# Transposing the first two tiles on TensorE, narrower and wider sample products, and moved steps in a streaming-encoder layer

## The chip, the cores and the metric

The kernel runs on all 8 cores of one Trainium2 chip. Each core computes one prompt stream of 4096 rows and two sample streams of 16 rows; the cores do not exchange data. The metric is the device time in microseconds (us) of the slowest core. Engines are named as in the profile: PE is TensorE (PEld its weight loads), DVE is VectorE, ACT is ScalarE, POOL is GpSimd, SP is SyncE, whose instruction stream here only issues DMAs.

## What is computed

One encoder layer on rows of width 1024: a feed-forward block (F1), a mixer (M), a second feed-forward block (F2), each with a norm in front and behind and a residual.

```python
def swiglu(x, w_gate, w_up, w_down):            # 1024 -> 2816 -> 1024
    return (silu(x @ w_gate) * (x @ w_up)) @ w_down

def layer_forward(x, mixer, norm_g, f1_g, f1_u, f1_d, w_in, ln_g, ln_b,
                  w_ba, w_bg, w_o, f2_g, f2_u, f2_d):
    x = x + 0.5 * rms_norm(swiglu(rms_norm(x, norm_g[0]), f1_g, f1_u, f1_d), norm_g[1])
    h = rms_norm(x, norm_g[2])
    q, k, v, u, gv, ga, gb = split(h @ w_in)
    u = gelu(u)
    vn = layer_norm(gelu(gv), ln_g, ln_b)
    attn, gm, state = mixer(q, k, v, u, vn)     # window attention; spatial gating
    merged = sigmoid(ga) * (attn @ w_ba) + sigmoid(gb) * (gm @ w_bg)
    x = x + rms_norm(merged @ w_o, norm_g[3])
    x = x + 0.5 * rms_norm(swiglu(rms_norm(x, norm_g[4]), f2_g, f2_u, f2_d), norm_g[5])
    return x, state
```

x_prompt is (8, 4096, 1024), x_sample (16, 16, 1024), all float32 in memory; products run in bf16 here.

## The kernel before

**Stages.** The 4096 prompt rows of a core are 8 tiles of 512. The 32 sample rows are one more tile, the rider: it lies in 64 partitions or columns, stream 0 in 0 to 15 and stream 1 in 32 to 47, the rest being padding. `STAGES` is the list of stages k. Stages 0, 1 and 2 are F1 on two tiles each, a pair: tiles 0 and 1, 2 and 3, 4 and 5. Stage 3 (`LONE`) is F1 on tile 6 and the rider. Then mixers (M) alternate with feed-forward stages whose gate and up parts were computed inside the mixer (`star`); the last mixer and the last F2 carry the rider too. Stage 2 is called `CONST`, stage 4 `FIRST_M`, and stage 5, F1 of tile 7, `LAST_F1`.

**An F stage.** 11 steps j, each with a gate piece and an up piece of weights (i = 2j and 2j+1), each piece two groups of 8 products of 512 columns for each tile; the column blocks are numbered fc = 0 to 21. ACT takes silu of a gate bank, DVE multiplies it with the up bank into `act`. Then 11 down pieces (i = 22 to 32), first for one half of the output columns, then for the other. Gate and up banks are used in turn, so the product of fc waits for the evacuation of fc - 2. Evacuated halves of a pair go through ACT (squares) and DVE (`post_norm`), which may begin only when all transposes of the stage behind have landed (`hT_sem(k + 1, 1)`), since tile 1's rows wait for them in `post`.

**Weights.** A piece is 128 x 2048 bf16, and `ring` holds six. In stage 0 POOL's queue casts pieces of F1 from float32 in memory straight into the ring (`ring_cast`), and SP writes each back to `wsc`, from where later stages load it (`ring_next`). Piece i + 6 is fetched when the last product of piece i is done. The mixer's and F2's pieces are cast from memory to memory by POOL's queue (`convert_some`), a few in each step of stages 1 to 4 and 6.

**Activations.** The rows x of a tile are loaded; ACT squares and sums them (`squares_of`), DVE finds 1/rms (`prenorm_rstd`, `first_rstd`) and writes the normed rows in bf16 (`prenorm_out`, hb), and eight-block DMA transposes on SP's queue (`h_transpose`) make `hT` from them, one for 128 rows. For the next stage this lies inside the running one: `norm_at(k)` is the step j at which the squares begin, DVE follows two steps later, and `first` is the piece i of SP's list from which one transpose follows each piece. For stage 0 nothing hides it: x, squares, norms, transposes and then the first product stand one behind the other.

**Order.** Each engine's program is written out by hand and runs in order, so a wait of one instruction holds everything behind it. On SP's list an issue also blocks while its queue is full.

**What the steps touch.** `first_groups` (PE's first products), `down_wait` and the loop of `ffn` on PE, `rider_pair` and `fm_group` with `columns(hTs, 64)` (the rider's products: weights stationary, 64 columns moving), the lines with `[:tl.P, :]` (the rider's other products: 64 columns of the rider stationary, 512 or 256 weight columns moving), ACT's blocks `squares_of_x(LAST_F1)` and `squares_of_x(FIRST_M)` in stage 3, SP's `bias_tables` (which moves the bias table `skew`, 2 MB in rows of 1 KB from memory to memory), and POOL's `convert_some(4)` behind the steps of the first mixer, ahead of its merges.

## Time and profile before

| | |
|---|---|
| runs | median 3089.17 us of 3 (3029.7 to 3365.81) |
| profiled execution | 3043.26 us |
| its span, slowest core (6) | 3041.4 us, of 3021.1 to 3041.4 on the eight |
| granted TensorE clock, mean | 0.991 to 0.992 on all cores |
| PE, DVE, ACT, POOL busy | 96%, 45%, 32%, 9% of the span |
| PE's share of the chain that ended last | 83%, DMA 7%, SP's queue 4% |

The time is the device's for the whole program, the span runs from a core's first instruction to its last. Busy is the share of the span in which the engine had an instruction in work; a product counts from its start to its end, and neighbours overlap, so the time that one costs is read from start to start. An idle gap of an engine is shown with what released the instruction behind it.

### The profile page before, as it was taken

How to read it: one execution, taken by the hardware profiler on the slowest of the kernel's cores; microseconds unless marked ns; L12 is line 12 of the kernel's file. 1: busy time of each engine (PE TensorE's matmuls, PEld its weight loads, DVE VectorE, ACT ScalarE, POOL GpSimd, SP SyncE). 2: the span in 40 equal slices, each digit the busy share in tenths (PEclk: the TensorE clock that was granted, in tenths of full speed). 3: DMA queues.
4: the chain of work that ended last, by engine and by line, in shares of the span. 5: the costliest groups of instructions: out<-in, count | busy, mean ns of one | idle time of the engine just before them, and what ended most of it. 6: DMA issues, size and time to landing. Idle time of an engine off the chain costs nothing.

```text
span 3041.4 us, 47483 instructions; the slowest of 8 cores (3021.1 to 3041.4 us)
## 1 busy us (share of the span) xinstructions
PE 2908.0 (96%) x15349; PEld 1361.6 (45%) x15652; DVE 1379.1 (45%) x2451; ACT 975.5 (32%) x2509; POOL 288.2 (9%) x406
## 2 busy tenths in 40 slices
PE   4999997999899989999999999999999999999997
PEld 1444443444444434444444444444444444444453
DVE  2222221321325653654564575475475366456522
ACT  2201211121215414523532542541551452353221
POOL 1110120100001110110101101101001011020100
PEclk9999999999999999999999999999999999999999
DMA  9997998998997999998778778778877967867762
GB/s 227 174 197 168 240 161 162 210 176 166 231 242 211 215 219 291 208 224 260 205 181 268 226 183 246 249 183 233 262 179 217 279 181 216 235 154 182 208 197 91
DMA packets 523424, 635.33 MB, mean 209 GB/s; under 512 B 313696, under 2 KB 399312, under 8 KB 523056
## 3 DMA queue, kind: packets, MB, share of 16 engines
q1 hardware_dynamic: 421664, 580.11, 70.6%
q0 software_dynamic: 101520, 52.17, 15.3%
q8 instruction: 132, 2.16, 0.3%
q14 instruction: 108, 0.88, 0.1%
HBM read 548.23 MB, written 104.78 MB: 215 GB/s over the span
## 4 chain that ended last, share of the span: by engine, by line
PE 83%; DMA 7%; SPq 4%; issue 2%; DVE 2%; ACT 1%; DVEq 0%; ACTq 0%; POOL 0%; POOLq 0%
PE ps L642 50%; PE ps L714 19%; PE ps L872 4%; PE ps L1034 3%; PE ps L991 3%; DMA ring<-wsc 3%; SPq L1829 2%; PE ps L766 2%; DMA x<-xp 1%; DMA hbuf<-area 1%; PE ps L787 1%; DMA x1d<-x 1%; SPq L1894 1%; ACT area L1152 1%; DMA ring<-f1g 0%
## 5 line engine op out<-in xcount | busy, mean ns | idle before, releaser
L642 PE MATMUL ps<-hT,ring 128*128 128x512 bf16 x7208 | 1643.4, 380 | 54.7 <-DMA hT<-hbuf 21.7
L642 PEld LDWEIGHTS ps<-hT,ring 128*128 128x128 bf16 x7392 | 709.7, 98 | 875.4 <-issue 62.4
L714 PE MATMUL ps<-ring,area 128*128 128x512 bf16 (+1 forms) x2843 | 637.8, 382 | 33.8 <-DVE post L1342 16.0
L714 PEld LDWEIGHTS ps<-ring,area 128*128 128x128 bf16 (+1 forms) x2904 | 282.3, 99 | 387.0 <-issue 62.2
L1104 ACT ACTIVATE junk<-ps 128x512 bf16<-128x512 f32 (+1 forms) x198 | 117.1, 599 | 863.6 <-PE ps L714 527.1
L1398 DVE TENSOR_TENSOR area<-ps,sgt 128x512 bf16<-128x512 f32 x220 | 126.7, 595 | 428.3 <-PE ps L642 409.9
L1152 ACT ACTIVATE area<-sgt,nm 128x256 bf16<-128x256 f32 (+1 forms) x512 | 251.2, 493 | 107.0 <-DVE nm L1481 103.3
L1133 ACT ACTIVATE sgt<-ps 128x512 f32<-128x512 f32 x220 | 109.8, 521 | 469.1 <-PE ps L642 437.4
L1342 DVE TENSOR_TENSOR post<-ps,gpoF 128x512 f32<-128x512 f32 x104 | 67.9, 687 | 414.2 <-ACT junk L1104 364.4
L1476 DVE TENSOR_TENSOR sgt<-ps,x 128x1024 f32<-128x1024 f32 (+1 forms) x128 | 154.1, 1204 | 183.9 <-PE ps L766 183.9
L642 PE MATMUL ps<-area,ring 128*128 128x512 bf16 x841 | 195.2, 381 | 1.2
L1599 DVE SCALAR_TENSOR_TENSOR post<-post,ps 128x512 f32<-128x512 f32 x176 | 120.6, 686 | 161.6 <-ACT post L1251 161.1
L1251 ACT ACTIVATE post<-ps 128x512 f32<-128x512 f32 x176 | 104.3, 592 | 224.9 <-PE ps L642 219.8
L1481 DVE TENSOR_REDUCE nm<-sgt 128x4 f32<-128x1028 f32 (+1 forms) x128 | 154.5, 1207 | 13.5 <-DVE sgt L1476 0.5
L1608 DVE SCALAR_TENSOR_TENSOR area<-post,ps 128x512 bf16<-128x512 f32 x176 | 117.9, 683 | 47.1 <-PE ps L642 46.9
L1357 DVE SCALAR_TENSOR_TENSOR x<-post,rpost,x 128x1024 f32<-128x1024 f32 x80 | 98.4, 1280 | 74.0 <-DMA x<-x2d 61.4
L642 PEld LDWEIGHTS ps<-area,ring 128*128 128x128 bf16 x864 | 84.0, 98 | 100.7 <-issue 2.8
L1719 POOL TENSOR_TENSOR dsk<-nm,sink 128x8 f32<-128x8 f32 x64 | 12.7, 199 | 1227.0 <-DVE nm L1481 1227.0
L1086 ACT ACTIVATE junk<-x 128x1024 bf16<-128x1024 f32 x96 | 100.9, 1051 | 81.7 <-DVE x L1357 46.8
L1034 PE MATMUL ps<-ring,area 128*128 128x512 bf16 x502 | 111.5, 379 | 2.4 <-DMA ring<-wsc 1.8
L991 PE MATMUL ps<-area,ring 128*128 128x512 bf16 x503 | 111.7, 379 | 0.8 <-DMA area<-obuf 0.3
L872 PE MATMUL ps<-ring,hT 128*128 128x512 bf16 x496 | 110.3, 379 | 0.9 <-issue 0.2
(168 smaller groups left out, 1838.1 us busy)
## 6 DMA issues: line engine op xcount, KB each, us to landing
ring<-wsc SPq DMA_DIRECT2D x660, 512.0 KB, 5.0
x<-x1d SPq DMA_DIRECT2D x16, 2048.0 KB, 10.8
x<-xp SPq DMA_DIRECT2D x14, 2048.0 KB, 18.2
wsc<-ring SPq DMA_DIRECT2D x33, 512.0 KB, 11.8
x2d<-x SPq DMA_DIRECT2D x32, 512.0 KB, 6.8
yp<-x SPq DMA_DIRECT2D x32, 512.0 KB, 4.8
x1d<-x SPq DMA_DIRECT2D x28, 512.0 KB, 14.0
x<-x2d SPq DMA_DIRECT2D x7, 2048.0 KB, 14.0
```

The lines of the kernel that those rows point to most:

```text
L642: ins = e.matmul(out=out, lhsT=ring[:, slot, kc * 256 + lc * 128:kc * 256 + (lc + 1) * 128], rhs=rhs_of(kc), start=(kc == 0), stop=(kc == 7))
L714: ins = e.matmul(out=down_bank(k, i, half, tt)[:tl.P, :], lhsT=act[:, fc, tt * 128:tt * 128 + tl.P], rhs=ring[:, sd, at + n * 512:at + (n ...
L872: ins = e.matmul(out=out, lhsT=hT[:, kc, tt * 128:(tt + 1) * 128], rhs=ring[:, slot, kcl * 512:(kcl + 1) * 512], start=(kc == 0), stop=(kc ...
L991: ins = e.matmul(out=bank(k, 1, c % 4), lhsT=ring[:, slot, kc * 256 + (c % 2) * 128:kc * 256 + (c % 2 + 1) * 128], rhs=AT[:, kc, :], start ...
L1034: ins = e.matmul(out=down_bank(k, i, half, tt)[:tl.P, :], lhsT=m[:, kc, tt * 128:tt * 128 + tl.P], rhs=ring[:, slot, kcl * 512:(kcl + 1) * ...
L1104: e.activation(out=out[:tl.P, :], in_=down_bank(k, i, half, tt)[:tl.P, :], func=AF.Square, accum_out=pss[:tl.P, half, c:c + 1]).then_inc(S ...
L1152: ins = e.activation(out=Pb[:, g % 2, h4 * 256 + lo:(h4 + 1) * 256], in_=negS[:, g % 2, h4, lo:256], func=AF.Exp, scale=-1.0, bias=nm[:, u ...
L1398: e.tensor_tensor(out=act_of(k, i)[:, fc, 0:tl.NC], in0=gate_bank(k, i, fc, 1)[:, 0:tl.NC], in1=sgt[:, 2 * i + fc % 2, 0:tl.NC], op=ALU.mu ...
L1476: e.tensor_tensor(out=negS[:, g % 2, :, lo:256].rearrange("p (c h) x -> p c h x", c=2), in0=pair.rearrange("p (c h x) -> p c h x", c=2, h= ...
L1481: e.tensor_reduce(out=nm[:, u, 4 * p:4 * p + 4], in_=negS[:, g % 2, :, lo:257], axis=mybir.AxisListType.X, op=ALU.min).then_inc(S["ttr"], ...
L1599: e.scalar_tensor_tensor(out=t2b[:, i % 4, :], in0=t2b[:, i % 4, :], scalar=1.0, in1=rot_bank(k, (kind, i)), op0=ALU.add, op1=ALU.mult).th ...
L1608: e.scalar_tensor_tensor(out=actx[:, i, :], in0=t2b[:, i % 4, :], scalar=0.5, in1=rot_bank(k, (kind, i)), op0=ALU.mult, op1=ALU.mult).then ...
```

## The change

Seven edits.

1. PE turns tiles 0 and 1: 32 products of 128 columns a tile with an identity matrix moving (`turn_rows`), into eight banks; ACT copies the even blocks into `hT`, DVE the odd ones. Tile 0's first four pieces (0 to 3) come before tile 1's transposes and its first four. The eight DMA transposes of stage 0 go. Tile 1's rows are loaded in four DMAs, and SP loads stage 1's rows behind piece 4, not 1.
2. The rider's products with stationary weights move 32 columns instead of 64 (`real`), in F1, F2, u, Q, ga, gb and the gating branch.
3. The rider's products with a stationary rider take 128 columns instead of 64, the upper 64 being the next block or padding, so that the output has 128 partitions, of which 64 are read. `act` of the rider is zeroed once in each stage for it.
4. `norm_at` becomes 5, 6, 6 for stages 0, 1, 2, and SP issues the transposes of stages 1 and 2 from piece 18 on, two behind each piece; those of stage 0 begin at 17, singly.
5. The table `skew` is moved from piece 16 to piece 27 of stage 2.
6. In stage 3 the squares of the next tiles are taken one at a time, between the silus of fc 12 to 15 and 18 to 21, instead of four in a block.
7. The four casts ahead of the first mixer's merges go into its value steps 4 to 7.

```diff
-        self.P, self.NC, self.ntt = (64, 64, 1) if self.sample else (128, TT, 4)
+        self.P, self.NC, self.ntt = (64, 32, 1) if self.sample else (128, TT, 4)
...
-    return {0: 4, 1: 7, 2: 7}.get(k, 99)
+    return {0: 5, 1: 6, 2: 6}.get(k, 99)
...
+            def real(src):
+                return lambda kc: src[:, kc, :].rearrange("p (s x) -> p s x", s=2)[:, :, 0:16]
...
+            def turn_rows(i):
+
+                for r0 in ((0,) if i == 0 else (0, 4)):
+                    chunks = range(r0, 8 if i == 0 else r0 + 4)
+                    for tt in range(4):
+                        w.wait_ge("hb", 0, i, tt)
+                        for c in chunks:
+                            if tt == 0 and i == 0 and c == 0:
+                                w.wait_ge("setup", "ident")
+                            if tt == 0 and i == 0 and c == 7:
+                                w.wait_ge("tst")
+                            if tt == 0 and r0:
+                                w.wait_ge("hTv" if c % 2 else "hTa", i, c - 4)
+                            ins = e.matmul(out=turn_bank(i, c)[:, tt * 128:(tt + 1) * 128], lhsT=hb_of(0, i, tt)[:, c * 128:(c + 1) * 128],
+                                           rhs=ident[:, :], start=True, stop=True)
+                            if tt == 3:
+                                ins.then_inc(S["tpe"], up("tpe", i, c))
...
                 for i in range(2):
-                    hT_ready(0, i)
-                    if i:
-                        w.wait_ge("ld", "tst")
-                    for kind in range(2):
-                        n, slot = slot_of(0, kind)
+                    turn_rows(i)
+                    for piece in range(4):
+                        j, kind = piece // 2, piece % 2
+                        n, slot = slot_of(0, piece)
...
+                            for kc in range(8):
+                                if piece == 0 and lc == 0:
+                                    w.wait_ge("hTv" if kc % 2 else "hTa", i, 4 if i and kc == 0 else kc)
...
-                                ins = e.matmul(out=down_bank(k, i, half, tt)[:tl.P, :],
-                                                   lhsT=act[:, fc, tt * 128:tt * 128 + tl.P],
+                                    ins = e.matmul(out=down_bank(k, i, half, tt),
+                                                   lhsT=actsp[:, fc * 64:fc * 64 + 128] if tl.sample else act[:, fc, tt * 128:tt * 128 + 128],
...
-                                ins = e.matmul(out=a3[0:64, :], lhsT=hTs[:, kc, 0:64], rhs=ring[:, slot, kcl * 512:(kcl + 1) * 512],
+                                ins = e.matmul(out=a3, lhsT=hTsp[:, kc * 64:kc * 64 + 128], rhs=ring[:, slot, kcl * 512:(kcl + 1) * 512],
...
-                        rider_pair(a3, AT_U, "u", c // 2, columns(hTs, 64), 64)
+                        rider_pair(a3, AT_U, "u", c // 2, real(hTs), 32)
...
+                if k == 0:
+                    for i in range(2):
+                        for c in range(0, 8, 2):
+                            w.wait_ge("tpe", i, c)
+                            e.copy(out=hT_of(0, i)[:, c, :], in_=turn_bank(i, c)).then_inc(S["hTa"], up("hTa", i, c))
+                        for fc in range(4):
+                            silu(0, i, fc)
                 for j in range(11):
-                    if k == LONE and j == 6:
-                        squares_of_x(LAST_F1)
-                    if k == LONE and j == 10:
-                        squares_of_x(FIRST_M)
                     for fc in (2 * j, 2 * j + 1):
+                        if k == LONE and 12 <= fc < 16:
+                            squares_of(LAST_F1, 0, fc - 12)
...
+                if k == 1:
+                    w.wait_ge("tpe", i, 7)
+                elif k:
...
+            def turned(i, chunks):
+                for c in chunks:
+                    w.wait_ge("tpe", i, c)
+                    e.tensor_copy(out=hT_of(0, i)[:, c, :], in_=turn_bank(i, c)).then_inc(S["hTv"], up("hTv", i, c))
...
-            for i in range(2):
-                first_rstd(i)
-                for tt in range(4):
-                    prenorm_out(0, i, tt)
...
+            first_rstd(0)
+            for tt in range(4):
+                prenorm_out(0, 0, tt)
+            turned(0, (1, 3, 5, 7))
+            first_rstd(1)
+            for tt in range(4):
+                prenorm_out(0, 1, tt)
+                if tt < 2:
+                    gated(0, 0, tt)
+            for fc in range(2, 4):
+                gated(0, 0, fc)
+            turned(1, (1, 3, 5, 7))
...
-                            convert_some(1)
-                if k == FIRST_M:
-                    convert_some(4)
+                            convert_some(2 if k == FIRST_M and i >= 4 else 1)
...
-            w.wait_ge("xl1", "pre", 0)
+            w.wait_ge("xr3", 0)
             for i in range(2, NSLOT):
                 ring_cast(i)
...
-                elif (k, i) == (CONST, 16):
+                elif (k, i) == (CONST, 27):
...
-                first = {0: 14, 1: 19, 2: 19, 3: 24}.get(k, 0)
+                first = {0: 17, 1: 18, 2: 18, 3: 24}.get(k, 0)
+                at_once = 2 if k in (1, 2) else 1
...
-                    if 0 <= i - first < len(ahead):
-                        h_transpose(k + 1, *ahead[i - first])
+                    if i >= first:
+                        for sub in ahead[at_once * (i - first):at_once * (i - first + 1)]:
+                            h_transpose(k + 1, *sub)
```

PE's first products. `ident` is the identity, `hbuf` and `post` hold the normed rows of tiles 0 and 1, L677 is a transpose, L698 a product of `first_groups`. Before:

```order
L651 MATMUL ps<-tab 16x384
L642 MATMUL ps<-hT,ring 128x512 x704
```

Now:

```order
L661 MATMUL ps<-tab 16x384
L677 MATMUL ps<-ident,hbuf 128x128 x32
L698 MATMUL ps<-hT,ring 128x512 x64
L677 MATMUL ps<-ident,post 128x128 x32
L698 MATMUL ps<-hT,ring 128x512 x64
L649 MATMUL ps<-hT,ring 128x512 x576
```

The 704 gate and up products of stage 0 are the same in number, but tile 0 has 64 before tile 1 has one.

ACT at the start: L1086 (now L1124) are squares, L1165 copies into `hT`, L1133 (now L1151) silu. Before:

```order
L1086 ACTIVATE junk,ssx<-x 128x1024 x8
L1133 ACTIVATE sgt<-ps 128x512 x16
```

Now:

```order
L1124 ACTIVATE junk,ssx<-x 128x1024 x4
L1322 ACTIVATE tab<-ps 16x384
L1124 ACTIVATE junk,ssx<-x 128x1024 x4
L1165 CAST hT<-ps 128x512 x4
L1151 ACTIVATE sgt<-ps 128x512 x4
L1165 CAST hT<-ps 128x512 x4
```

ACT's copies of tile 0 stand behind the squares of tile 1.

SP in stage 1, from the load of tile 5's rows to the end of the transposes (L1849, now L1930, loads a piece). Before:

```order
L1807 DMA x<-xp 128x4x1024
L1849 DMA ring<-wsc 128x2048 x8
L1829 DMA_TRANSPOSE hT<-hbuf 128x8x128
L1849 DMA ring<-wsc 128x2048
L1829 DMA_TRANSPOSE hT<-hbuf 128x8x128
L1849 DMA ring<-wsc 128x2048
L1829 DMA_TRANSPOSE hT<-hbuf 128x8x128
L1849 DMA ring<-wsc 128x2048
L1829 DMA_TRANSPOSE hT<-hbuf 128x8x128
L1849 DMA ring<-wsc 128x2048
L1829 DMA_TRANSPOSE hT<-post 128x8x128
```

Now:

```order
L1888 DMA x<-xp 128x4x1024
L1930 DMA ring<-wsc 128x2048 x7
L1910 DMA_TRANSPOSE hT<-hbuf 128x8x128 x2
L1930 DMA ring<-wsc 128x2048
L1910 DMA_TRANSPOSE hT<-hbuf 128x8x128 x2
L1930 DMA ring<-wsc 128x2048
L1910 DMA_TRANSPOSE hT<-post 128x8x128 x2
L1930 DMA ring<-wsc 128x2048
L1910 DMA_TRANSPOSE hT<-post 128x8x128 x2
```

Before, three more transposes of `post` follow, one behind each further piece; now the eighth stands behind the fourth piece.

## Rows read from the trace of the kernel before

**Rows 1.** The page's first part: engine, busy us, share of the span, instructions.
```profile
PE 2908.0 (96%) x15349; PEld 1361.6 (45%) x15652; DVE 1379.1 (45%) x2451; ACT 975.5 (32%) x2509; POOL 288.2 (9%) x406
```

**Rows 2.** Timeline of PE: start us, busy us, what, [idle before and its releaser].
```profile
40.89 8.81 PE L642 MATMUL ps<-hT,ring 128*128 128x512 bf16 x32 [21.74 <-DMA hT<-hbuf]
50.79 62.32 PE L642 MATMUL ps<-hT,ring 128*128 128x512 bf16 x282 [1.09 <-DMA hT<-post]
115.22 35.09 PE L642 MATMUL ps<-hT,ring 128*128 128x512 bf16 x151 [2.10 <-DMA ring<-f1g]
...
481.91 39.55 PE L714 MATMUL ps<-ring,area 128*128 128x512 bf16 x172 [15.98 <-DVE post L1342]
684.97 65.31 PE L714 MATMUL ps<-ring,area 128*128 128x512 bf16 x286 [4.87 <-DMA ring<-wsc]
821.04 3.19 PE L642 MATMUL ps<-hT,ring 128*128 128x512 bf16 x7 [9.63 <-ACT sgt L1133]
...
1124.03 41.03 PE L714 MATMUL ps<-ring,area 128*128 128x512 bf16 x172 [5.81 <-DMA ring<-wsc]
```

**Rows 3.** Busy us by stretch: PE, PEld, DVE, ACT, POOL, then granted clock, DMA share, GB/s.
```profile
482.00:487.00 5.00, 4.95 (x17) 1.86 (x18) 3.95 (x7) 0.00 (x0) 0.00 (x0) 0.72 0.00 0
685.00:690.00 5.00, 5.00 (x13) 1.78 (x14) 0.00 (x0) 0.00 (x0) 0.00 (x0) 0.54 0.79 93
```

**Rows 4.** Timelines of DVE and ACT at the start.
```profile
17.66 4.87 DVE L1328 SCALAR_TENSOR_TENSOR hbuf<-x,rpre,gpre 128x1024 bf16<-128x1024 f32 x4 [0.19 <-DVE rpre L1305]
...
30.03 1.06 ACT L1086 ACTIVATE junk<-x 128x1024 bf16<-128x1024 f32 x1
```

**Rows 5.** DMA issues of 0 to 3 us and of 26.5 to 28 us: KB, us to landing.
```profile
ring<-f1u POOLq DMA_DIRECT2D x1, 512.0 KB, 28.0
...
ring<-f1u POOLq DMA_DIRECT2D x1, 512.0 KB, 12.8
```

**Rows 6.** Timeline of PE in the last mixer: products of 128 columns.
```profile
2621.86 1.95 PE L839 MATMUL ps<-ring,hT 128*128 128x128 bf16 x32
2623.65 0.40 PE L642 MATMUL ps<-hTs,ring 128*128 128x64 bf16 x8
```

**Rows 7.** The same, later: products of the rider between those of the tile.
```profile
2804.65 0.63 PE L642 MATMUL ps<-x,ring 128*128 128x64 bf16 x16
2805.11 3.62 PE L642 MATMUL ps<-area,ring 128*128 128x512 bf16 x16
2808.57 0.63 PE L642 MATMUL ps<-x,ring 128*128 128x64 bf16 x16
...
2822.92 0.56 PE L642 MATMUL ps<-x,ring 128*128 128x32 bf16 x16
2823.32 1.02 PE L991 MATMUL ps<-area,ring 128*128 128x512 bf16 x4
...
2835.88 1.05 PE L1034 MATMUL ps<-ring,x 128*64 128x512 bf16 x4
...
2840.42 1.05 PE L1034 MATMUL ps<-ring,x 128*64 128x512 bf16 x4
```

**Rows 8.** PE's groups by shape: busy us, mean ns, idle before.
```profile
L714 PE MATMUL ps<-ring,area 128*64 128x512 bf16 x88 | 23.5, 386 | 0.0
```

**Rows 9.** Chain of waits, stage 1's last transpose: start us, us, what.
```profile
466.29 14.62 DMA hT<-post
```

**Rows 10.** Timeline of SP's queue in stage 2, and that DMA's us to landing.
```profile
639.36 0.68 SPq L1857 DMA_DIRECT2D skew<-tsc  x1
...
skew<-tsc SPq DMA_DIRECT2D x1, 2048.0 KB, 43.8
```

**Rows 11.** Timeline of ACT in stages 1 and 3: squares that waited for their rows.
```profile
381.24 1.06 ACT L1086 ACTIVATE junk<-x 128x1024 bf16<-128x1024 f32 x1 [0.89 <-DMA x<-xp]
...
815.17 1.06 ACT L1086 ACTIVATE junk<-x 128x1024 bf16<-128x1024 f32 x1 [14.88 <-DMA x<-xp]
```

**Rows 12.** Timeline of POOL's queue behind the first mixer's steps.
```profile
1062.41 2.40 POOL L1684 DMA_DIRECT2D wsc<-f2d  x3
```

More of the change, by code:

```diff
@@ L663, in first_groups @@
                         name = "up" if kind else "gate"
-                        for fc in range(2):
-                            fm_group(gate_bank(0, i, fc, kind), slot, fc, columns(hT_of(0, i), TT)).then_inc(
-                                S[name], up(name, 0, i, fc))
+                        for lc in range(2):
+                            fc = 2 * j + lc
+                            if j:
+                                w.wait_ge("act" if kind else "silu", 0, i, fc - 2)
+                            for kc in range(8):
+                                if piece == 0 and lc == 0:
+                                    w.wait_ge("hTv" if kc % 2 else "hTa", i, 4 if i and kc == 0 else kc)
+                                ins = e.matmul(out=gate_bank(0, i, fc, kind), lhsT=ring[:, slot, kc * 256 + lc * 128:kc * 256 + (lc + 1) * 128],
+                                               rhs=hT_of(0, i)[:, kc, :], start=(kc == 0), stop=(kc == 7))
+                            ins.then_inc(S[name], up(name, 0, i, fc))
@@ L1074, in x_ready @@
                     w.wait_ge("xd", made_by(k), 0, tt)
-                elif k == 0 and not i:
-                    w.wait_ge("xq%d" % tt, 0)
+                elif k == 0:
+                    w.wait_ge(("xr%d" if i else "xq%d") % tt, 0)
                 else:
@@ L1106, in post_squares, with silu @@
                             marks.value[("sqo", k, i, half, tt)] = marks.value[("sqo", "junk", q)]
-            def silu_temp(k, i, fc):
-                tl = STAGES[k].tiles[i]
-                return sgt[:, 2 * i + fc % 2, 0:tl.NC]
+            def silu(k, i, fc):
+                n = STAGES[k].tiles[i].NC
+                w.wait_ge("gate", k, i, fc)
+                if fc >= 2:
+                    w.wait_ge("act", k, i, fc - 2)
+                e.activation(out=sgt[:, 2 * i + fc % 2, 0:n], in_=gate_bank(k, i, fc, 0)[:, 0:n],
+                             func=AF.Silu).then_inc(S["silu"], up("silu", k, i, fc))
             def ffn(k):
@@ L1407, in ffn @@
                                     prenorm_out(k + 1, i, tt)
-                    if k == LONE and 7 <= j < 9:
-                        for tt in (2 * j - 14, 2 * j - 13):
+                    if k == LONE and 8 <= j < 10:
+                        for tt in (2 * j - 16, 2 * j - 15):
                             prenorm_out(LAST_F1, 0, tt)
+                    if st.rider and j == 1:
+                        e.memset(actsp[:, 1408:1472], 0.0).then_inc(S["pad"], up("pad", k))
                     if k == 0 and j == 8:
```

130 lines of the change are left out of this document (78 added, 52 removed).

## The prediction

> **What bounds the kernel now.** I read four views. The page comes first: PE is busy 96% of the span [rows 1], so only two things can shorten the run, fewer or shorter products, and PE's idle gaps. PE's timeline then gives the gaps with their releasers [rows 2]. Nearly all lie in the first 1124 us, and the large ones have four causes: DMA transposes (to 40.89, before 481.91), a late piece of weights (115.22, 684.97, 1124.03), and ACT (821.04). The granted clock says what a gap costs beyond itself [rows 3]. The timelines of the releasing engines and the times to landing say whether the change removes the cause or only renames it [rows 4, 5, 9 to 12]. A product of 512 columns costs 3.46 / 16 = 0.216 us from start to start [rows 7], a piece of a pair 32 x 0.216 = 6.91 us. The last engine at work in every stage is PE, so a gap removed there is taken off the end.
>
> **The start.** Before, tile 0's normed rows are ready at 17.66 + 4.87 = 22.5, and the first product starts at 40.89 [rows 2, 4]: 18.4 us are transposes and the queue ahead of them. The first 32 products take 8.81 us, where 6.91 would do: 1.9 us more, as 1.2 GHz instead of 2.4 costs for the first of them. Tile 1's 32 start at 50.79 and both tiles have done pieces 0 to 3 at 50.79 + 6.91 + 13.82 = 71.5.
>
> Now: PE needs for 32 transposes 1.79 us, 56 ns each from start to start, by the 128-column products [rows 6]; most run while the rows are made, so the banks are full at about 23.5. But ACT's copies stand behind the squares of tile 1, which end at 30.03 + 1.25 = 31.3 before. There they ran one behind the other since all of tile 1's rows landed together at 30.03 - 3 x 1.24 = 26.3; in four loads three of them are done earlier, and the last ends about 27.5. Four copies of some 0.6 us follow (no such copy is in the trace; silu of the same bank takes 0.6 us), so products begin at 28.2. Weights: piece 1 was issued at 2.65 and landed 28.0 us later, at 30.7 [rows 5]; it is needed at 28.2 + 1.9 + 3.5 = 33.6, so it is in time. Piece 3 was issued at 27.6 and landed 12.8 later, at 40.4 [rows 5], beside transposes that are gone; it is needed at 40.4 too. Tile 0 thus ends its four pieces at 28.2 + 1.9 + 13.8 = 43.9. The turn to tile 1 is not hidden: two rounds of 16 transposes (0.9 us each) and of two copies on each engine (1.2 us each), less some overlap, some 3.9 us. Its rows are ready by then: 1/rms from 31.4, four norms of 1.2 us, two multiplies between, 38 to 41. Then 13.8 us: both tiles are through at 61.6. **Gain 9.9 us.** Bounds: 4 (copies wait for 31.3, piece 3 is 3 us late), 12 (copies at once).
>
> By the Trainium skill's page "TensorE: Matmul & The Clock Gate", Part 4, a PE transpose took about 275 ns in one kernel and does not help to raise the clock. Taken for these 64, that would be 17.6 us instead of 3.6; no row here shows a transpose, these are ordinary products with the identity, and I go by rows 6.
>
> **The wait before 115.22.** The 2.10 us are a cast that was late because write-backs stood behind SP's late constants, and those behind the loads of stage 1's rows. These loads now come after them, and the transposes are off the queue. The casts are needed 10 us earlier, the constants are issued some 14 us earlier. I take the gap and the slow products behind it (about 1.7 us) as gone: **3.8 us**; bounds 3.8 and -4.
>
> **Narrow products.** 64 columns cost 0.46 / 16 = 28.9 ns, 32 columns 0.40 / 16 = 25.0 ns [rows 7]. There are 352 in each of two F stages and 64 for each of u, Q, ga, gb and the gating branch: 1024 x 3.9 ns = **4.0 us**; bounds 3 and 5. Halving the columns does not halve the cost.
>
> **Wide stationary operand.** 16 products of the tile and 4 of the rider take 2840.42 - 2835.88 = 4.54 us; 20 at 0.216 are 4.32 [rows 7]. The 64-wide operand thus costs 0.22 / 4 = 55 ns more for each product. There are 88 of them in the F stages [rows 8], 32 of 512 columns in the last mixer and 8 of 256: 128 x 55 ns = **7.0 us**; bounds 5 and 8. The zeroing and the wait for one more block of `act` are hidden: DVE is idle between its products, and the next block is written a step earlier than the down products begin, save at the last, where nothing further is waited for.
>
> **Stage 1's transposes.** The 15.98 us before 481.91 are `post_norm` waiting for the eighth transpose, which starts at 466.29 and takes 14.62 [rows 2, 9]. Two for each piece from piece 18 put it behind piece 21, which ends at 428. Four may block SP for some 9 us each at worst, so it lands by 428 + 36 = 464; the first evacuation is due at 466. The gap goes, and with it the slow products: 0.28 x 5 = 1.4 us [rows 3]. **17.4 us.** What is late next are tile 5's rows: they landed at 381.2, when ACT had waited 0.89 us for them [rows 11]; now ACT asks 13.8 us earlier, at 367, and holds silu of fc 14 to 384. PE needs that at 386.5, so it just fits. Bounds 11 (six us of a wait there) and 18. The pieces queued behind the pairs of transposes have a lead of five pieces, 34 us.
>
> **The table.** `skew` was issued at 639.36 and landed 43.8 us later, at 683.2; the piece that PE lacked came at 684.97 [rows 2, 10]. Moved to piece 27 it has the casts of stage 2 mostly behind it and no transposes after it. Behind it stand tile 4's rows (for the residual at about 750) and stage 3's pieces 1 and later, needed from 753. I take the gap and its 0.46 x 5 = 2.3 us of slow products as gone [rows 3]: **7.2 us**; bounds 8 and -8 (the gap comes back at stage 3's start, with 4 us more).
>
> **Stage 3's squares.** ACT waits 14.88 us for tile 7's rows, to 815.17, then does four squares, and PE starts at 821.04 [rows 2, 11]. The load is issued where it was. One square instead of four stands ahead of silu: 3 x 1.25 = **3.7 us**, the rest of the gap and its slow products stay. Bounds 0 and 12 (rows earlier).
>
> **The merges.** Four casts stood behind the first mixer's steps, three of them issued at 1062.41 [rows 12]; PE then lacked a piece for 5.81 us before 1124.03 [rows 2]. Three go 15 to 40 us earlier, one or two stay. Half the gap, **3 us**; bounds -3 (earlier casts slow the transposes of P instead) and 8.
>
> Sum: 9.9 + 3.8 + 4.0 + 7.0 + 17.4 + 7.2 + 3.7 + 3 = 56.0 us. From the profiled execution's 3043.3 us that leaves **2987 us**, 1.8% less. This execution lies 46 us under the median of the runs shown and 14 above their lowest, so the sum is against a quick one. About 2% (61 us, 2982 us) is what a measurement can tell from no change.
>
> **Rivals.**
> A. More goes: at the start of stage 3 the rows come earlier too, and the merges' gap closes whole. For it: both are DMA waits, and traffic has gone from the queue. Against: x1d's stores ahead of that load are unchanged. 12 us more: 2975. Chance 0.22.
> B. Moved waits: the table holds stage 3's pieces and tile 4's rows as it held stage 2's (43.8 us to landing [rows 10]), and ACT is late in stage 1. 7.2 + 8 + 6 less: 3008. Against: the casts beside it are fewer. Chance 0.14.
> C. The start pays little: each transpose waits for the one before to end. 32 products last 1.95 us with 1.79 from first start to the next group's [rows 6], so one alone lasts 1.95 - 31 x 0.056 = 0.21 us, and 64 of them 13.6 instead of 3.6: 10 us less, 2997. Against: rows 6 load new weights every time and still pipeline. Chance 0.05. The Trainium skill's page on TensorE named above would have it so, with its 275 ns.
> D. The narrow and wide products change nothing, PE being paced by weight loads: 11 us less, 2998. Rows 7 speak against it. Chance 0.05.
> E. Slower than before: stage 0 becomes bound by casts. Slots 0 to 3 are now held until tile 1 has used them, and casts 6 to 9 are issued within 10 us. If a cast came every 9.5 us instead of the 6.91 that PE takes, the 27 casts left would cost 27 x 2.6 = 70 us, 3057. It decides at 6.91 us a cast; in the profile PE waited only once, 2.10 us, in all of stage 0 [rows 2]. Chance 0.03.
> The forecast itself has 0.51.
>
> **How the numbers follow.** The forecast's own spread is about 15 us each way, so some 0.35 of its 0.51 lie under 2982, 0.18; with A whole that is 0.40, and a little of the rest, 0.41 for faster by over 2%. Slower by over 2% needs E at more than its price and gets 0.02. Within 2%: 0.57. The range: all lower bounds together (19 us gained) give 3024, all upper ones (76) 2967; both at once are unlikely, but one run differs from another by 14 to 46 us as told, which only adds above. I take 2962 to 3032.
>
> **What would show it.** Right: the first 512-column product at 28 to 30 us, the 129th at 47 to 49; no gap near 113, 466 or 680 on the old scale; 25 ns between the rider's narrow products and 0.216 us between its wide ones; a gap of about 6 us left in stage 3, released by ACT. Wrong: PE waiting on `ring<-f1g` or `ring<-f1u` again and again in stage 0; a wait for `ring<-wsc` or for DVE's residual at stage 3's start; ACT waiting over 16 us in stage 1 with a gap of PE behind it; 128-column products at over 0.1 us each.

## The result, and the profile after

The changed kernel takes 0.989 of the time of before (95% interval 0.987 to 0.992), about 32 us less: 3002 us where before takes 3034. 3002 us lies inside the forecast range and on the right side, but 15 us above the 2987 us I forecast, and the profiled execution, 3036.72 us, lies above the range. Of the 56.0 us in my sum little more than half arrived.

The spans and granted clocks of three cores in the profiled execution; the other five have 2990.2 to 3000.2 us at 0.993 or 0.994:

```profile
core 2: 3021.8 us, clock 0.983
core 3: 3035.2 us, clock 0.981
...
core 6: 2997.3 us, clock 0.994
```

Cores 2 and 3 had a lower granted clock in this one execution, and the page is that of core 3. I leave both out and read core 6, whose rows stand before the prediction, and the median of the other cores. PE on the page of after:

```profile
PE 2952.4 (97%) x15716; PEld 1374.6 (45%) x15716; DVE 1387.5 (46%) x2463; ACT 977.9 (32%) x2518; POOL 288.7 (10%) x407
```

**PE's timeline on core 6**, the start (L677 are the transposes, L698 the first products, both as in [rows 2] with the idle time and its releaser at the end):

```profile
18.70 2.10 PE L677 MATMUL ps<-ident,hbuf 128*128 128x128 bf16 x16 [1.71 <-DVE hbuf L1383]
...
25.71 8.49 PE L698 MATMUL ps<-hT,ring 128*128 128x512 bf16 x31 [2.52 <-ACT hT L1165]
35.40 3.61 PE L698 MATMUL ps<-hT,ring 128*128 128x512 bf16 x16 [1.20 <-DMA ring<-f1g]
40.16 3.61 PE L698 MATMUL ps<-hT,ring 128*128 128x512 bf16 x16 [1.15 <-DMA ring<-f1u]
43.61 1.06 PE L677 MATMUL ps<-ident,post 128*128 128x128 bf16 x16
45.32 1.66 PE L677 MATMUL ps<-ident,post 128*128 128x128 bf16 x16 [0.65 <-ACT hT L1165]
47.85 13.76 PE L698 MATMUL ps<-hT,ring 128*128 128x512 bf16 x62 [0.87 <-DVE hT L1450]
```

Products begin 2.5 us earlier than forecast, wait 1.20 and 1.15 us for the casts of pieces 2 and 3, and both tiles are through at 47.85 + 13.76 = 61.6. The gaps that are left in the first 1130 us:

```profile
453.39 39.31 PE L752 MATMUL ps<-ring,area 128*128 128x512 bf16 x173 [1.48 <-DVE post L1397]
...
778.02 1.89 PE L649 MATMUL ps<-hT,ring 128*128 128x512 bf16 x8 [3.38 <-ACT sgt L1151]
...
804.32 3.57 PE L649 MATMUL ps<-hT,ring 128*128 128x512 bf16 x8 [10.04 <-DMA ring<-wsc]
...
1011.97 0.59 PE L825 MATMUL ps<-Vaug,hbuf 128*128 128x64 bf16 x8 [3.74 <-DMA hbuf<-area]
...
1026.80 3.61 PE L649 MATMUL ps<-hT,ring 128*128 128x512 bf16 x16 [3.10 <-DVE post L1672]
...
1050.23 0.59 PE L825 MATMUL ps<-Vaug,hbuf 128*128 128x64 bf16 x8 [7.15 <-DMA hbuf<-area]
```

Against [rows 2]: the 15.98 us in stage 1 are 1.48, the 4.87 in stage 2 and the 5.81 at stage 5 are gone, but the 9.63 us for ACT in stage 3 have become 3.38 for ACT and 10.04 for weights. The first mixer waits for the transposes of P, the exponentials of its attention (`hbuf<-area`), where core 6 before had one such gap of 2.90 us.

**The time by step.** A PE that waits for nothing shows the same length on every core, so I cut each core's span at the starts of the first and the last down product of each stage. "Gate and up" is from the last down product behind to the first of the stage, a "block" the down products. Us; the medians are over the undisturbed cores.

| step | before, core 6 | after, core 6 | gained | medians, before and after | gained | forecast |
|---|---|---|---|---|---|---|
| start to stage 0's block | 199.8 | 185.8 | 14.0 | 197.4, 187.2 | 10.2 | 13.7 |
| stage 1, block | 93.3 | 78.6 | 14.7 | 93.3, 76.3 | 17.0 | 17.4 |
| stage 2, block | 82.9 | 75.8 | 7.1 | 83.1, 75.8 | 7.3 | 7.2 |
| stage 3, gate and up | 100.6 | 102.2 | -1.6 | 99.0, 100.1 | -1.1 | 5.1 |
| stage 3, block | 50.9 | 48.6 | 2.3 | 50.9, 48.6 | 2.3 | 2.4 |
| first mixer, to stage 5's block | 216.3 | 223.6 | -7.3 | 214.9, 219.6 | -4.7 | 3 (with the two below) |
| stage 5, block | 40.6 | 37.8 | 2.8 | 39.4, 37.8 | 1.6 | |
| next mixer, to stage 7's block | 210.1 | 205.3 | 4.8 | 204.8, 206.9 | -2.1 | |
| behind stage 7's block, to the last down product | 1613.9 | 1606.7 | 7.2 | 1614.7, 1607.2 | 7.5 | 7.2 |

The steps left out (stage 0's block of 75.8, stage 1's and 2's gate and up part of 152.2, stage 7's block of 37.8, and the last 15.0 behind the last down product) are equal. The forecast column is my terms dealt out over the places where they act; it sums to 56.0, core 6 to 44.0, the medians to 38.0.

### The profile page after: what moved, and what is told of

Same layout as the page of the kernel before. It is cut to its first block, busy times and chain, and to the rows that moved or that the text cites. A ratio compares the mean times of both kernels' runs of the same rounds, so it can differ in the third digit from the quotient of the medians.

```text
span 3035.2 us, 47968 instructions; the slowest of 8 cores (2990.2 to 3035.2 us)
## 1 busy us (share of the span) xinstructions
PE 2952.4 (97%) x15716; PEld 1374.6 (45%) x15716; DVE 1387.5 (46%) x2463; ACT 977.9 (32%) x2518; POOL 288.7 (10%) x407
## 4 chain that ended last, share of the span: by engine, by line
PE 88%; DMA 5%; SPq 2%; issue 1%; DVE 1%; ACT 1%; DVEq 0%; POOL 0%; ACTq 0%; POOLq 0%
PE ps L649 54%; PE ps L752 19%; PE ps L1071 4%; PE ps L910 4%; PE ps L1029 4%; SPq L1910 2%; DMA hbuf<-area 2%; PE ps L804 2%; DMA x1d<-x 1%; PE ps L825 1%; ACT area L1199 1%; PE ps L698 1%; DMA x<-xp 1%; DMA ring<-wsc 1%; DMA ring<-f1u 1%
## 5 line engine op out<-in xcount | busy, mean ns | idle before, releaser
L649 PEld LDWEIGHTS ps<-hT,ring 128*128 128x128 bf16 x7264 | 700.5, 98 | 848.9 <-issue 81.6
L752 PE MATMUL ps<-ring,area 128*128 128x512 bf16 x2904 | 641.8, 384 | 3.6 <-DVE post L1397 1.9
L752 PEld LDWEIGHTS ps<-ring,area 128*128 128x128 bf16 x2904 | 286.2, 99 | 356.4 <-issue 42.4
L1151 ACT ACTIVATE sgt<-ps 128x512 f32<-128x512 f32 x220 | 108.4, 515 | 430.1 <-PE ps L649 407.0
L1124 ACT ACTIVATE junk<-x 128x1024 bf16<-128x1024 f32 x96 | 101.0, 1052 | 97.6 <-DVE x L1412 46.6
L1071 PE MATMUL ps<-ring,area 128*128 128x512 bf16 x512 | 112.3, 379 | 0.0
## 6 DMA issues: line engine op xcount, KB each, us to landing
x<-xp SPq DMA_DIRECT2D x13, 2048.0 KB, 18.4
```

What stands on the lines that cost most here:

```text
L649: ins = e.matmul(out=out, lhsT=ring[:, slot, kc * 256 + lc * 128:kc * 256 + (lc + 1) * 128], rhs=rhs_of(kc), start=(kc == 0), stop=(kc == 7))
L752: ins = e.matmul(out=down_bank(k, i, half, tt), lhsT=actsp[:, fc * 64:fc * 64 + 128] if tl.sample else act[:, fc, tt * 128:tt * 128 + 128] ...
L1071: ins = e.matmul(out=down_bank(k, i, half, tt), lhsT=mTsp[:, kc * 64:kc * 64 + 128] if i else mT[:, kc, tt * 128:tt * 128 + 128], rhs=ring ...
```

## The experiments

Two theories stood against each other for the missing 12 to 18 us. **T, transfers:** in stage 3 and in the first mixer the DMA engines are full, and a wait taken away there comes back as a wait for the next transfer. **Q, queue:** SP's waits for stores and the order on its queue set the gaps, whatever the volume. For the mixer the matching pair was **M** (the casts slow P's transposes) and a shift of all its transfers. All kernels start from the changed kernel, and the numbers are medians over cores unless a core is named. Where no ratio is given, a kernel was read from one execution of its own, core by core. Edits 3, 5, 6 and 7 were undone one at a time; edits 1, 2 and 4 were not, and what they are worth is read from the steps above.

**Edit 5 undone** (`(CONST, 27)` back to `(CONST, 16)`).

> The changed kernel with edit 5 undone: the table is moved at piece 16 of stage 2 again. Read on cores at a clock of 0.99: the down block of stage 2 (75.8 us in the changed kernel, 83 before) and the gate and up part of stage 3 (98.6 to 102.3 us, where 22 pieces at 3.86 us would be 85). Theory T (transfers): from 735 us on the DMA engines are full (share 0.95 to 1.1 in each stretch of 10 us) until stage 3's last gap is over, so each removed wait comes back as another, for weights; the 2 MB moved at 687 are part of that load, so without them stage 3's part is 3 to 6 us shorter, while stage 2's block is 5 to 7 us longer; the whole within 3 us of the changed kernel. Theory Q (queue): stage 3's gaps come from the order on SP's queue (SP waits for stores at pieces 7 and 11 and issues 4 MB of rows together), whatever the volume; then stage 3's part stays at 98 to 102 us and the whole is 5 to 7 us longer.

Stage 2's block took 85.7 us and stage 3's part 99.8. So the move is worth 9.9 us beside the other edits, more than my 7.2, and it took nothing from stage 3. Theory T in the form that any 2 MB less help stage 3 missed, and the 98 to 102 us of Q came. In the changed kernel the table is issued at 686.67 and landed 25.3 us later, at 712, instead of after 43.8 [rows 10], so it was out of the way before stage 3. PE in stage 2 of the kernel with edit 5 undone, core 6:

```profile
651.84 13.97 PE L752 MATMUL ps<-ring,area 128*128 128x512 bf16 x64 [2.66 <-DMA ring<-wsc]
...
678.86 49.97 PE L752 MATMUL ps<-ring,area 128*128 128x512 bf16 x224 [5.80 <-DMA ring<-wsc]
```

**Edit 7 undone.**

```diff
-                            convert_some(2 if k == FIRST_M and i >= 4 else 1)
+                            convert_some(1)
+                if k == FIRST_M:
+                    convert_some(4)
```

> The changed kernel with edit 7 undone: one cast in each of the first mixer's value steps 1 to 7, four ahead of the merges. Theory M: the doubled casts in value steps 4 to 7 slow the transposes of P, so PE waits for them (7 to 9 us in one gap at 1041 to 1051 and 2 to 4 us before, on each core); with the edit undone the gap of 7 to 9 us falls to under 2, the 5.8 us for a piece of weights before the merges' end come back in part, and the span from stage 3's last down product to stage 5's first (223.6 us on core 6, 217 to 220 on others) falls by 3 to 7 us. Rival: the gaps stem from the mixer having moved 30 us ahead of its other transfers (rows, stores), and the casts are innocent; then the 7 to 9 us stay and the wait for weights comes on top: 3 to 6 us longer.

The mixer's part is 215.3 us instead of 219.6, stage 5's block 39.4 instead of 37.8, the next mixer's part 205.8 instead of 206.9: together 3.8 us less, almost what the three took before (460.5 against 459.1). PE on core 6:

```profile
1034.02 0.39 PE L825 MATMUL ps<-Vaug,hbuf 128*128 128x64 bf16 x8 [1.39 <-DMA hbuf<-area]
1064.18 13.97 PE L1071 MATMUL ps<-ring,area 128*128 128x512 bf16 x64 [1.95 <-DMA ring<-wsc]
1084.92 40.81 PE L752 MATMUL ps<-ring,area 128*128 128x512 bf16 x176 [6.77 <-DMA ring<-wsc]
```

The wait for P falls from 7.15 to 1.39 us, that for weights is back. Theory M holds for the longest of these waits: edit 7 traded the one for the other and lost by it.

**Edit 6 undone** (the squares in two blocks of four, and DVE's norms and SP's transposes one step earlier, which edit 6 had moved along).

> The changed kernel with edit 6 undone: in stage 3 the squares stand in two blocks of four again, DVE's and SP's steps one earlier. Theory T (transfers): the time is set by what the DMA engines must move, so the wait for ACT grows to some 6 to 9 us and the wait for weights at about 800 us shrinks by as much: stage 3's gate and up part stays within 2 us of 98.6 to 102.3. Rival S: the squares in a block cost what I forecast, 3.7 us or more: the part is 3 to 6 us longer.

96.3 us against 100.1: shorter than T allows (96.6), and the opposite of S. In this part edit 6 did not gain 3.7 us, it cost 3.8; with the down block behind it the stage takes 145.7 us instead of 148.7.

**No casts in stage 3.**

```diff
-                    convert_some({1: 2, 2: 1 if j % 4 == 3 else 2, 3: j % 2}[k])
+                    convert_some({1: 2, 2: 1 if j % 4 == 3 else 2, 3: 0}[k])
...
+                if k == FIRST_M:
+                    convert_some(2)
                 w.wait_ge("ugelu", k, 0, 7)
+                if k == FIRST_M:
+                    convert_some(3)
```

> The changed kernel without the five casts of stage 3; the first mixer issues them ahead of its middle steps (two behind its zeroing of P, three behind the last gelu of u), the rest as in the changed kernel. Theory T (transfers): the casts took about a fifth of what the DMA engines did in stage 3; without them its gate and up part falls from 98.6 to 102.3 us to 88 to 92, the whole by 7 to 10 us less what the mixer loses to five casts more (0 to 5): 2988 to 3000 on an undisturbed core becomes 2983 to 2993. Theory Q (queue): the part stays at 96 to 100 us, as SP's waits for stores stand where they stood.

Stage 3's gate and up part is 85.0 us on all eight cores, the 22 pieces at PE's own pace, with SP's waits for stores where they were. That rules out Q and goes beyond the 88 to 92 us that T promised. The share of the 16 engines by queue, 735 to 835 us, core 6, first the changed kernel (q1 is SP's, q0 POOL's):

```profile
q1 hardware_dynamic: 10162, 23.21, 82.1%
q0 software_dynamic: 4492, 2.26, 24.0%
...
ring<-wsc SPq DMA_DIRECT2D x21, 512.0 KB, 12.3
```

And without the casts:

```profile
q1 hardware_dynamic: 13864, 25.92, 90.3%
...
ring<-wsc SPq DMA_DIRECT2D x25, 512.0 KB, 7.7
```

Columns are packets, MB and share; in the issues KB and median us to landing. The casts took a quarter of the engines' time for a tenth of the bytes, counted as written. A packet of theirs is 503 bytes and takes 0.240 x 1600 / 4492 = 0.085 us, a packet of SP's 2284 bytes and 0.129 us: per byte three times as dear. The mixer, which got five casts more, took 225.6 us, 6.0 more where I expected 0 to 5; the median span is 2986.3 instead of 2994.3.

**Edit 3 undone** (outputs `[:tl.P, :]` and 64-wide stationary operands again).

> The changed kernel with edit 3 undone: the rider's 64 rows are a 64-wide stationary operand again. By the forecast each of the 128 products gains 55 ns from the wide operand: stage 3's down block goes from 48.6 back to 50.9 us, and what follows the first mixers (1607.2 us from the down block of stage 7 on, 1614.7 before) to 1611.8; the whole 7 us longer. Rival: PE's weight loads set the pace in either form, and the gain seen there comes from the 32-column products; then 48.6 and 1607 stay.

50.9 and 1611.4 us: 2.3 + 4.2 = 6.5 us for the 128 products, 51 ns each. PE in the last mixer, four wide products between two rows, first the changed kernel, then this one:

```profile
2797.18 1.03 PE L1071 MATMUL ps<-ring,x 128*128 128x512 bf16 x4
2798.05 3.62 PE L1071 MATMUL ps<-ring,area 128*128 128x512 bf16 x16
2801.50 1.03 PE L1071 MATMUL ps<-ring,x 128*128 128x512 bf16 x4
```

```profile
2791.10 1.05 PE L1071 MATMUL ps<-ring,x 128*64 128x512 bf16 x4
2792.08 3.63 PE L1071 MATMUL ps<-ring,area 128*128 128x512 bf16 x16
2795.64 1.05 PE L1071 MATMUL ps<-ring,x 128*64 128x512 bf16 x4
```

4.32 us for 20 products against 4.54, as [rows 7] had it. What is left of the 7.5 us behind stage 7, 3.3, I put down to the 32-column products, whose sum has 2.6 there; edit 2 was not undone by itself.

**Where edit 6 loses.** Three kernels ask this. In the first only the second tile's squares are a block again, at fc 20.

> The changed kernel, but in stage 3 the second tile's four squares (those of the first mixer's tile) stand in one block at fc 20 again, where they stood before; the first tile's stay single at fc 12 to 15. Theory L: what edit 6 lost is that ACT now asks for the second tile's rows at fc 18, two column blocks or 7.7 us earlier than at fc 20, and holds silu there until they land; then stage 3's gate and up part is that of the kernel with both blocks, 95 to 98 us (the changed kernel: median 100.1). Rival P: it is lost at the first tile's squares, in SP's and DVE's steps moved by one; then it stays at 99 to 101 us.

99.4 us, as rival P had it: it is not the second tile. In the second the residual's 2 MB go behind piece 22:

```diff
-                    elif k == LONE and i == 15:
+                    elif k == LONE and i == 22:
                         x_load(k, 0, "res")
```

> The changed kernel, but in stage 3 the load of tile 6's rows for the residual (2 MB into area) is issued behind piece 22, not 15; nothing needs it before the mixer. Theory R (order within the full DMA engines): with single squares PE runs on 3.8 us earlier behind the first rows, SP issues this load 3.7 us earlier, and the pieces of weights that PE wants next stand behind it; issued later, it is out of their way, and stage 3's gate and up part falls from 100.1 (median core) to 92 to 96 us, at most 8 less (2 MB at 250 GB/s). Theory T alone (volume up to the last gap): the same 2 MB are still moved in the same stage, but behind the last gap, so it too gives up to 8 us. Rival: the gap is that of SP's waits for stores at pieces 7 and 11; then the part stays at 98 to 101 us.

99.1 us: nothing, within the spread of the cores, and R and T alone both missed. The 2 MB stand behind the pieces that are late, not ahead. What does stand ahead shows on POOL's and SP's queues. Core 6 of the changed kernel, then of the one with blocks:

```profile
780.52 0.83 POOL L1764 DMA_DIRECT2D wsc<-f2g  x1 [18.11 <-PE ps L649]
...
783.95 0.37 SPq L1888 DMA_DIRECT2D x<-x1d  x1
...
x<-x1d SPq DMA_DIRECT2D x1, 2048.0 KB, 18.4
ring<-wsc SPq DMA_DIRECT2D x4, 512.0 KB, 20.3
```

```profile
787.16 0.37 SPq L1887 DMA_DIRECT2D x<-x1d  x1
...
790.01 0.84 POOL L1763 DMA_DIRECT2D wsc<-f2g  x1 [24.62 <-PE ps L649]
...
x<-x1d SPq DMA_DIRECT2D x1, 2048.0 KB, 12.4
ring<-wsc SPq DMA_DIRECT2D x2, 512.0 KB, 14.9
```

And core 6 of the kernel before:

```profile
823.29 0.37 SPq L1807 DMA_DIRECT2D x<-x1d  x1
...
824.85 0.83 POOL L1684 DMA_DIRECT2D wsc<-f2g  x1 [25.94 <-PE ps L642]
...
x<-x1d SPq DMA_DIRECT2D x1, 2048.0 KB, 12.1
```

The cast is tied to PE's progress (the gate of fc 14), the rows to the stores. Let go earlier by the single square, PE sends the cast ahead of the rows, and these and the pieces behind them need 5 to 6 us more to land. Counted from stage 2's last down product, the rows of core 6 are issued at 63.7 and 63.9 us in these two kernels and land at 82.1 and 76.3.

It is the same on the other cores. Before, the rows go 0.4 to 2.6 us ahead of the cast on all eight and need 9.6 to 13.6 us; in the changed kernel the cast goes 0.9 to 4.3 us ahead on all eight, and they need 14.8 to 18.4. In the kernel with blocks the rows are ahead on six cores, which take 95.0 to 97.7 us for the part, and the cast is ahead by 0.4 us on two, which take the longest, 98.0 and 99.0.

The third kernel keeps the single squares and moves this cast one step:

```diff
-                    convert_some({1: 2, 2: 1 if j % 4 == 3 else 2, 3: j % 2}[k])
+                    convert_some({1: 2, 2: 1 if j % 4 == 3 else 2, 3: j in (1, 3, 5, 8, 9)}[k])
```

> The changed kernel, but stage 3's fourth cast goes with step 8 instead of 7 (steps 1, 3, 5, 8, 9); the five casts stay in the stage. On all six undisturbed cores of the changed kernel this cast was issued 0.9 to 4.3 us ahead of the second tile's rows and of the four pieces behind them; with the squares in blocks PE is held longer and it came up to 3 us after them, or within 0.4. Theory K: that is what edit 6 costs: PE, let go earlier by the single squares, lets POOL put a cast ahead of the rows and pieces that PE is about to lack; with the cast a step later the stage's gate and up part is 95 to 97.5 us (blocks 96.3, changed kernel 100.1, both medians). Rival: the place of one cast is indifferent while the DMA engines are full, and the part stays at 99 to 101 us.

97.0 us (92.9 to 98.7), within theory K's 95 to 97.5. The rows took 10.1 us to landing on core 6, 9.5 to 11.1 on all:

```profile
791.56 0.37 SPq L1888 DMA_DIRECT2D x<-x1d  x1
...
798.41 0.83 POOL L1764 DMA_DIRECT2D wsc<-f2g  x1 [32.39 <-PE ps L649]
...
x<-x1d SPq DMA_DIRECT2D x1, 2048.0 KB, 10.1
ring<-wsc SPq DMA_DIRECT2D x3, 512.0 KB, 12.9
```

The place of one cast thus carries 3.1 of edit 6's 3.8 us. Its median is made of cores that lie up to 6 us apart, and on four of them the down block behind takes 50.3 us instead of 48.6; for the whole stage the cast gives 2.2 (146.5 us) of 3.0. The rest stays unexplained. The whole kernel did not get shorter, 2996.5 us on the median core, as stage 1's block took 79.8 us in this execution and not 76.3.

**The start.**

```diff
-            w.wait_ge("xr3", 0)
+            w.wait_ge("xr1", 0)
             for i in range(2, NSLOT):
```

> The changed kernel, but at the start POOL's casts of pieces 2 to 5 wait for the second of tile 1's four row loads, not the fourth. In the changed kernel PE waited 0.4 to 3.3 us for pieces 2 and 3 on the cores read, so the start gained 10.2 us on the median core where the forecast had 13.7. Theory W: earlier casts end that wait, and the time to stage 0's first down product falls from 187.2 (median) to 184 to 186 us. Rival X: the casts then take the DMA engines from tile 1's rows, whose squares stand ahead of ACT's copies of tile 0; the first product moves from 25.9 to 27 or later and the total stays at 187 or more.

186.7 us against 187.2, the first product at 26.4 against 25.9: nothing either way, and W and X both missed. PE still waits for piece 3 (`ring<-f1u`) on six cores, 0.46 to 2.25 us. On core 6 the casts were issued 4.1 us earlier, and PE started on piece 3 no sooner (42.53 against 40.16); why they land when they do stays open.

**The casts spread over the whole run.**

```diff
+            convert_some(2)                        # behind stage 0's last ring cast
...
-                    convert_some({1: 2, 2: 1 if j % 4 == 3 else 2, 3: j % 2}[k])
+                    convert_some({1: 2, 2: 1 if j % 4 == 3 else 2, 3: 0}[k])
+                if k < LONE:
+                    w.wait_ge(hT_sem(k + 1, 1), k + 1, 1)
+                    convert_some(2)
...
-                            convert_some(2 if k == FIRST_M and i >= 4 else 1)
+                            convert_some(1)
+                if k == FIRST_M + 2:
+                    convert_some(1)
...
+                if k == FIRST_M:
+                    convert_some(2)                # behind the merges
```

> The changed kernel with the casts at other places: two behind stage 0's last ring cast, two each when the last transpose of stages 1 and 2 has landed, none in stage 3, one in each of the first mixer's value steps 1 to 7, two behind its merges, and one more behind the next mixer's steps. Theory T (transfers): the casts cost nothing where the DMA engines have room (share 0.2 to 0.7 at 215 to 245, 475 to 495 and 665 to 690 us), so stage 3's gate and up part is 85 us as without its casts, the span from its last down product to stage 5's first 213 to 216 us instead of 219.6, stage 5's wait for weights (1.6 us) is gone: an undisturbed core takes 2970 to 2978 us, against 2993 for the median core of the changed kernel. Rival Q: each cast added in stages 0 to 2 delays the write-backs, rows or transposes there by as much; those stages grow by 5 us or more and the whole stays at 2985 or above.

The ratio to before is 0.982 (0.978 to 0.986), the median core 2966.7 us where I expected 2970 to 2978. Stage 3's part is 85.0, the mixer's 207.5, stage 5's block 37.8. Two cores pay in stage 1's gate and up part (158.8 and 155.1 instead of 152.2), the first of them here:

```profile
293.92 3.57 PE L649 MATMUL ps<-hT,ring 128*128 128x512 bf16 x8 [3.74 <-DMA ring<-wsc]
```

The next kernel took the casts out of the mixer's value steps altogether.

> As the kernel with the casts spread, but none in the first mixer's value steps: three behind stage 0, three each behind stages 1 and 2, two at the mixer's start, three behind its merges, the rest behind the next mixer's steps. Theory M: the transposes of P wait for nothing but the casts beside them, so the span from stage 3's last down product to stage 5's first falls from 213 to 216 us to 204 to 208 us; the whole another 5 to 9 us less, 2963 to 2972 on an undisturbed core. Rival: P's transposes are late by their own rows and stores too; the span stays at 210 us or more.

The mixer's part is 204.7 us on seven of eight cores, and no wait for P is left, as theory M had it. But the whole missed, 2977.8 us on the median core where I expected 2963 to 2972: the third cast behind stage 0 costs stage 1's gate and up part 6.6 us (158.8), and the casts pushed out of the mixer cost the next one 12 (219.0). PE there, core 6:

```profile
1126.01 19.00 PE L649 MATMUL ps<-hT,ring 128*128 128x512 bf16 x78 [2.60 <-DMA ring<-wsc]
1149.04 8.75 PE L649 MATMUL ps<-hT,ring 128*128 128x512 bf16 x32 [3.60 <-DMA ring<-wsc]
...
1281.54 0.59 PE L825 MATMUL ps<-Vaug,hbuf 128*128 128x64 bf16 x8 [7.55 <-DMA hbuf<-area]
```

Ratio 0.988 (0.979 to 0.996). Last, none behind stage 0 and three each behind stages 1 and 2, with the value steps as in the first of these kernels:

> As the kernel with the casts spread, but none behind stage 0 (two there made PE wait 3 to 7 us in stage 1's gate and up part on two cores of eight) and three each behind stages 1 and 2. By theory T those three cost nothing where they are (the kernel without casts in the value steps had them there, with 75.8 us in both blocks), so every core's stage 1 is 152.2 + 75.8 us, stage 3's gate and up part 85.0, the mixer 206 to 211, and the spans are 2958 to 2972 us; the ratio to the kernel before 0.976 to 0.982. Rival: the casts of stage 1 delay the 8 stores and loads behind it, stage 2's part grows and the ratio is 0.983 or more.

0.983 (0.981 to 0.985). Stage 1's gate and up part is 152.2 on every core and stage 2 did not grow, as expected, but the spans run from 2959.1 to 2982.9 where I expected 2958 to 2972. Stage 3's part is 86.2 and 86.6 on two cores, the first mixer took 211.3 (207.5 in the first of these kernels) and the next 211.4 (206.1), though the casts of both mixers stand at the same places; why stays open. By the ratio it is no better than the first. Both beat the kernel before and, by their intervals, the changed kernel at 0.989; together they say that the places of the 24 casts that stood behind stage 2 are worth about 20 us.

## Why the prediction was right and wrong

- **The start (13.7 us):** right on core 6, 14.0, and the end of the first four pieces at 61.6 to the tenth. But two of its parts were off and cancelled: the products began at 25.7, not 28.2, since the rows came in four loads sooner than I took, and the wait for pieces 2 and 3, which I had in time, took 1.20 and 1.15 us. Rival C did not come: 16 transposes take 1.06 us at 43.61, so one adds under 0.07 us where C had 0.21. The first 32 were slower, 8 of them 1.01 us, which was my sign of being wrong ("over 0.1 us each"), but they ran while the rows were made and cost nothing. The Trainium skill's page "TensorE: Matmul & The Clock Gate", Part 4, has about 275 ns as the duration of one in PE's transpose mode. These are ordinary products with an identity, each adds a quarter of that, and the measurement decides. I put 1.9 us of the first products down to 1.2 GHz; they are as slow now (31 in 8.49 us), but the rows have a granted clock of 1.00 there before and after, so no row shows that cause. On the median core the start gained only 10.2: the gap before 115.22, which I took off for 3.8, was core 6's; it is 0.47 us on core 1 and absent on cores 0, 3 and 7.
- **Stage 1's transposes (17.4):** right, 14.7 and 17.0. **The table (7.2):** right, 7.1 and 7.3.
- **Narrow (4.0) and wide (7.0):** right; 6.5 for the wide ones by undoing them, 7.2 and 7.5 for both behind stage 7, where 7.2 was due.
- **Stage 3's squares (3.7): this step failed.** I wrote "One square instead of four stands ahead of silu: 3 x 1.25", as if the gap ended with ACT and nothing stood behind it. The part grew by 1.1 us where 5.1 less was due (1.4 of it narrow products). ACT's gap did shrink (9.63 to 3.38), and the wait for weights took its place and more; on the other undisturbed cores both gaps are waits for weights. What the runs showed in its place: PE's earlier step sends the fourth cast ahead of the rows and the pieces that it needs next, and in the blocks' kernel, where that order mostly stands as before, the part is 3.8 us shorter. I had the load issues and the landings, but of the DMA share only two windows, neither in stage 3. There it stood near 1 before the change too (the second last number of a row):

```profile
775.00:785.00 10.00, 9.95 (x82) 5.17 (x81) 3.98 (x6) 2.23 (x7) 0.83 (x1) 1.00 1.03 331
...
795.00:805.00 10.00, 9.89 (x81) 5.17 (x82) 2.47 (x6) 1.42 (x4) 0.83 (x1) 1.00 1.09 270
```

My bounds, 0 and 12, excluded a loss for no reason that a row gave.
- **The merges (3): failed too,** 5.2 us lost on the median core. Undoing the edit shows 3.8 of it. The mechanism stood in my own lower bound ("earlier casts slow the transposes of P instead"); I took half the old gap as gain although the value steps already ran beside P's transposes. That it is a trade of one transfer against another deserved a rival. The other 1.4 us are not accounted for.
- **Rival B** named the kind of loss, moved waits, but at the wrong edits: the table and ACT in stage 1 held, the squares and the merges did not. Its 3008 was nearer than my 2987, which is chance. A and E did not come.
- **The base.** My sum used the slowest core's gaps. Of the 56.0 us, 44.0 arrived on that core, 38.0 on the median one, 32 in the ratio. The slowest core is slowest because its waits were the longest of eight; in the next execution another core has them. Terms such as 3.8 and the 5.81 before stage 5 should have been read on all cores. I also called 3043.3 a quick execution. Against the 3034 us of before it is 9 us slow, and that hides 9 of the 24 us that the sum had too much: from 3034 it would have given 2978.
- **The range.** My lower bounds add up to 8 us and not to the 19 that I wrote, the upper ones to 75 and not 76. With 8 the low end would have been 3035 us, outside the range I took.

## What to carry to other kernels

Before taking a gap away, look at the DMA share in the stretch around it: where it stands at 1.0, a wait for ACT, weights or a transpose may only be the name of the transfer that came last, and moving traffic to a stretch with room can be worth more than the gap. The share alone does not decide it. Before the change it was over 1 in stage 2 as well, and there the forecast held; without the casts it was near 1 in stage 3, and PE waited for nothing. Core 6 of the kernel before, in stage 2, then of the one without casts, in stage 3:

```profile
665.00:675.00 10.00, 9.95 (x47) 4.54 (x47) 3.86 (x5) 1.11 (x2) 0.00 (x0) 1.00 1.24 150
```

```profile
745.00:755.00 10.00, 10.00 (x83) 5.09 (x82) 4.70 (x7) 2.06 (x6) 0.00 (x0) 1.00 1.02 311
```

So ask also which transfers go first once the gap is gone. A transfer tied to an engine's progress moves when that engine runs sooner, and may overtake the one that is waited for. And size a wait on all cores, not on the one that was slowest in the profile.

## What the runs showed of the hardware

- In stage 3, casts on POOL's queue, written in packets of about 500 bytes, took 24.0% of the 16 DMA engines for 2.26 MB, while SP's queue moved 23.21 MB in 82.1%. Without the five casts stage 3 took 15 us less.
- The same 2 MB of rows took 9.5 to 11.1 us to land where the cast was issued 4.6 to 7.6 us behind them and 14.8 to 18.4 where it was ahead (eight cores each).
- After the gap of 10.04 us the granted clock was 0.50, that is 1.2 GHz, for some 5 us more, and between 805 and 810 us PE started 20 products:

```profile
800.00:805.00 5.00, 0.68 (x2) 0.28 (x3) 0.00 (x0) 1.15 (x2) 0.00 (x0) 0.50 1.01 312
805.00:810.00 5.00, 5.00 (x20) 1.83 (x19) 0.00 (x0) 1.73 (x4) 0.84 (x1) 0.50 0.93 309
```
